# The expert choice of a diffusion step kernel, taken for one head or for two heads in a step

### Which function is being tuned?

```python
def peer(h, w_q, sub_keys, u, v):
    ...
    def block(xb):
        q = (xb @ w_q).astype(jnp.float32).reshape(TOK_BLOCK, PEER_HEADS, 2, PEER_DQ // 2)
        s1 = jnp.einsum('thd,hkd->thk', q[:, :, 0], k1)
        s2 = jnp.einsum('thd,hkd->thk', q[:, :, 1], k2)
        v1, i1 = lax.top_k(s1, PEER_TOPK)
        v2, i2 = lax.top_k(s2, PEER_TOPK)
        cand_s = (v1[..., :, None] + v2[..., None, :]).reshape(TOK_BLOCK, PEER_HEADS, PEER_TOPK * PEER_TOPK)
        cand_i = (i1[..., :, None] * PEER_NKEYS + i2[..., None, :]).reshape(TOK_BLOCK, PEER_HEADS, PEER_TOPK * PEER_TOPK)
        best_s, best_pos = lax.top_k(cand_s, PEER_TOPK)
        idx = jnp.take_along_axis(cand_i, best_pos, axis=-1)
        gate = jax.nn.softmax(best_s, axis=-1)
        ue = u[idx]
        act = jax.nn.gelu(jnp.einsum('td,thkd->thk', xb, ue).astype(jnp.float32), approximate=False)
        ve = v[idx]
        return jnp.einsum('thk,thkd->td', (gate * act).astype(xb.dtype), ve)
```

### What was edited?

`topk` handles two heads per call (`HB` = 2). The searches `top16` are as before, one per row. The grid of sums, the one-hot comparisons, products and sums, and the index arithmetic are issued once for both heads, on operands twice as wide. The grids now lie in the score rows that the pair has used up and in `cand`; two small tiles move into `gl`, so the first call of a unit also waits until TensorE has transposed `gl`. `eh` is raised once per pair, and `chosen_and_read` and GpSimd's wait go by pairs.

```diff
--- before.py
+++ after.py
@@ -37,6 +37,7 @@
 CU = 2
 CV = 2
 WG = 16
+HB = 2
 NG = P // WG
 WCH = 2
 NCU = H * TOPK // CU
@@ -135,7 +136,7 @@
 def choice(p, t):
 
     u = U0[p] + t
-    return [(("topk", u, hh), 7.5) for hh in range(H)] + [(("soft", u), 2)]
+    return [(("topk", u, hh), 15) for hh in range(0, H, HB)] + [(("soft", u), 2)]
 
 
 def spread(a, b, until=1.0):
@@ -162,10 +163,10 @@
     u = U0[p] + t
     heads = choice(p, t)
     share = TOPK // CU
-    out = [heads[0], heads[1]]
-    for hh in range(2, H):
-        out += [(("u", u, c), 2.6) for c in range((hh - 2) * share, (hh - 1) * share)] + [heads[hh]]
-    return spread(out + [heads[H]], beside), [(("u", u, c), 1) for c in range((H - 2) * share, NCU)]
+    out = [heads[0]]
+    for hh in range(HB, H, HB):
+        out += [(("u", u, c), 2.6) for c in range((hh - HB) * share, hh * share)] + [heads[hh // HB]]
+    return spread(out + [heads[-1]], beside), [(("u", u, c), 1) for c in range((H - HB) * share, NCU)]
 
 
 def plan():
@@ -454,16 +455,14 @@
         nb = sb("nb", [P, 2, 1])
         es = sb("es", [P, H])
         ri = sb("ri", [P, H])
-        v16 = sb("v16", [P, 2, TOPK])
-        i16 = sb("i16", [P, 2, TOPK], U32)
-        i16f = sb("i16f", [P, 2, TOPK])
+        v16 = sb("v16", [P, HB * 2, TOPK])
+        i16 = sb("i16", [P, HB * 2, TOPK], U32)
         cand = sb("cand", [P, 2, TOPK * TOPK])
         lt = cand[:, 0, 0:32].rearrange("p (i d g) -> p i d g", i=4, d=2)
-        pos = sb("pos", [P, TOPK], U32)
-        ab = sb("ab", [P, 2, TOPK], U32)
-        abf = sb("abf", [P, 2, TOPK])
+        pos = i16[:, 0:HB, :]
+        ab = sb("ab", [P, 2, HB * TOPK], U32)
         iota16 = sb("iota16", [P, TOPK])
-        pick = sb("pick", [P, 2, TOPK])
+        pick = i16[:, :, :].bitcast(F32).rearrange("p (s h) k -> p s h k", s=2)
         bs = sb("bs", [P, H, TOPK])
         gw = sb("gw", [P, 3, H, TOPK])
         gs = sb("gs", [P, 2, H])
@@ -471,6 +470,8 @@
         eidxT = sb("eidxT", [P, 3, P], I32)
         dot = sb("dot", [P, H * TOPK])
         gl = sb("gl", [P, H * TOPK])
+        i16f = gl[:, 0:HB * 2 * TOPK].rearrange("p (a k) -> p a k", k=TOPK)
+        abf = gl[:, HB * 2 * TOPK:HB * 4 * TOPK].rearrange("p (s n) -> p s n", s=2)
 
 
         acc = ps("acc", [P, D])
@@ -631,8 +632,8 @@
             for n, (u, col, table, _) in enumerate(GATHERS):
                 if table == "peer_u":
                     rows = eidx[:, u % 3, col:col + 1]
-                    if col % TOPK == 0:
-                        pool.wait_ge(C["eh"], H * u + col // TOPK + 1)
+                    if col % (HB * TOPK) == 0:
+                        pool.wait_ge(C["eh"], (H * u + col // TOPK) // HB + 1)
                 else:
                     rows = eidxT[:, u % 3, token(col):token(col) + 1]
                     if col == 0:
@@ -1456,32 +1457,42 @@
                     dve.wait_ge(C["ia"], before(k, "ia"))
                     if u >= 3:
                         dve.wait_ge(C["gv"], H * TOPK * (u - 2))
-                for s in range(2):
-                    top16(v16[:, s], i16[:, s], SS[:, 2 * hh + s, :], cand[:, 1, 0:NK])
-                v.tensor_copy(i16f[:, :, :], i16[:, :, :])
-                cv = cand[:, 0, :].rearrange("p (a b) -> p a b", b=TOPK)
-                link(v.tensor_tensor(cv, v16[:, 0, :].unsqueeze(2).to_broadcast([P, TOPK, TOPK]),
-                                     v16[:, 1, :].unsqueeze(1).to_broadcast([P, TOPK, TOPK]), ALU.add))
-                top16(bs[:, hh], pos, cand[:, 0, :], cand[:, 1, :])
-                v.tensor_scalar(ab[:, 0, :], pos[:, :], 4, None, ALU.logical_shift_right)
-                link(v.tensor_scalar(ab[:, 1, :], pos[:, :], TOPK - 1, None, ALU.bitwise_and))
-                link(v.tensor_copy(abf[:, :, :], ab[:, :, :]))
-                hot = [cand[:, s, :].rearrange("p (a b) -> p a b", b=TOPK) for s in range(2)]
+                    summed = [w for w in range(NU) if PLACE["gelu", w] < k]
+                    if summed:
+                        dve.wait_ge(C["tp"], after(("gelu", summed[-1]), "tp"))
+                grid = [P, HB, TOPK, TOPK]
+                rows = SS[:, 2 * hh:2 * (hh + HB), :].rearrange("p r k -> p (r k)")
+                for r in range(2 * HB):
+                    top16(v16[:, r], i16[:, r], SS[:, 2 * hh + r, :], cand[:, 1, 0:NK])
+                v.tensor_copy(i16f, i16[:, :, :])
+                best = v16[:, :, :].rearrange("p (h s) k -> p h s k", s=2)
+                which = i16f.rearrange("p (h s) k -> p h s k", s=2)
+                link(v.tensor_tensor(rows.rearrange("p (h a b) -> p h a b", a=TOPK, b=TOPK),
+                                     best[:, :, 0, :].unsqueeze(3).to_broadcast(grid),
+                                     best[:, :, 1, :].unsqueeze(2).to_broadcast(grid), ALU.add))
+                for j in range(HB):
+                    top16(bs[:, hh + j], pos[:, j, :], rows[:, j * TOPK * TOPK:(j + 1) * TOPK * TOPK], cand[:, 0, :])
+                posf = pos.rearrange("p h k -> p (h k)")
+                v.tensor_scalar(ab[:, 0, :], posf, 4, None, ALU.logical_shift_right)
+                link(v.tensor_scalar(ab[:, 1, :], posf, TOPK - 1, None, ALU.bitwise_and))
+                link(v.tensor_copy(abf, ab[:, :, :]))
+                hot = [src.rearrange("p (h a b) -> p h a b", a=TOPK, b=TOPK)
+                       for src in (rows, cand[:, :, :].rearrange("p s n -> p (s n)"))]
                 for op in range(3):
                     for s in range(2):
                         if op == 0:
-                            ins = v.tensor_tensor(hot[s], abf[:, s, :].unsqueeze(2).to_broadcast([P, TOPK, TOPK]),
-                                                  iota16[:, :].unsqueeze(1).to_broadcast([P, TOPK, TOPK]), ALU.is_equal)
+                            at = abf[:, s, :].rearrange("p (h k) -> p h k", k=TOPK)
+                            ins = v.tensor_tensor(hot[s], at.unsqueeze(3).to_broadcast(grid),
+                                                  iota16[:, :].unsqueeze(1).unsqueeze(1).to_broadcast(grid), ALU.is_equal)
                         elif op == 1:
-                            ins = v.tensor_tensor(hot[s], hot[s], i16f[:, s, :].unsqueeze(1).to_broadcast([P, TOPK, TOPK]),
-                                                  ALU.mult)
+                            ins = v.tensor_tensor(hot[s], hot[s], which[:, :, s, :].unsqueeze(2).to_broadcast(grid), ALU.mult)
                         else:
-                            ins = v.tensor_reduce(pick[:, s, :], hot[s], AX.X, ALU.add)
+                            ins = v.tensor_reduce(pick[:, s], hot[s], AX.X, ALU.add)
                     link(ins)
-                link(v.tensor_scalar(pick[:, 0, :], pick[:, 0, :], float(NK), float(l * EXPERTS), ALU.mult, ALU.add))
-                v.tensor_tensor(eidx[:, u % 3, hh * TOPK:(hh + 1) * TOPK], pick[:, 0, :], pick[:, 1, :], ALU.add)\
-                    .then_inc(C["eh"], 1)
-                dve.wait_ge(C["eh"], H * u + hh + 1)
+                link(v.tensor_scalar(pick[:, 0], pick[:, 0], float(NK), float(l * EXPERTS), ALU.mult, ALU.add))
+                v.tensor_tensor(eidx[:, u % 3, hh * TOPK:(hh + HB) * TOPK].rearrange("p (h k) -> p h k", k=TOPK),
+                                pick[:, 0], pick[:, 1], ALU.add).then_inc(C["eh"], 1)
+                dve.wait_ge(C["eh"], (H * u + hh) // HB + 1)
 
             def soft(k, u):
```

### What did one profiled run look like?

How to read it: one execution, slowest core, us unless ns; L and a number is a source line. 1 busy time by engine, 2 the same in 40 slices (tenths; PEclk the granted TensorE clock), 3 DMA queues, 4 the chain that set the end, 5 groups by cost and what they waited for, 6 DMA issues and landing times. The chain is left out here.

```text
span 4903.6 us, 51374 instructions
## 1 busy us (share of the span) xinstructions
PE 2893.3 (59%) x18926; PEld 1848.3 (38%) x18926; DVE 2869.8 (59%) x7112; ACT 608.4 (12%) x1307; POOL 2439.5 (50%) x2565
## 2 busy tenths in 40 slices
PE   6759668630766767556677662672076557547125
PEld 6555643420533554344246252351052242232000
DVE  1339772269336754687687558316944874865850
ACT  2211121200101110111011110210010110110000
POOL 0015255034355436654655754544536766766776
PEclk9679778665786579768778985796578567567556
DMA  6459578277699879999999997797769999999999
GB/s 220 146 193 355 217 259 292 83 252 285 216 415 389 330 300 411 367 400 365 399 358 392 406 371 258 289 343 309 282 204 416 398 396 419 398 402 416 403 420 372
DMA packets 447640, 1611.55 MB, mean 329 GB/s; under 512 B 55328, under 2 KB 57760, under 8 KB 445600
## 3 DMA queue, kind: packets, MB, share of 16 engines
q0 software_dynamic: 368640, 1342.34, 70.5%
q1 hardware_dynamic: 78752, 265.93, 14.6%
HBM read 1604.63 MB, written 3.44 MB: 328 GB/s over the span
## 5 line engine op out<-in xcount | busy, mean ns | idle before, releaser
L643 POOL DMA_INDIRECT ring<-in_peer_u,eidx x1280 | 1207.3, 943 | 1545.4 <-DVE dot L1505 773.4
L643 POOL DMA_INDIRECT ring<-in_peer_v,eidxT x1280 | 1231.8, 962 | 896.3 <-PE acc L930 511.7
L1505 DVE CUSTOM_DVE_ANT_0 ring<-ring,acc 128x1024 f32<-128x1024 f32 x1280 | 1498.2, 1217 | 137.3 <-DMA ring<-in_peer_u,eidx 116.2
L930 PE MATMUL acc<-ring,wz 128*32 128x512 f32 x5120 | 845.1, 753 | 419.2 <-DMA ring<-in_peer_v,eidxT 407.4
L930 PEld LDWEIGHTS acc<-ring,wz 128*32 128x32 f32 x5120 | 134.4, 120 | 916.7 <-issue 877.2
L883 PE MATMUL pp<-hT,wring 128*128 128x128 f32 x2560 | 346.8, 297 | 48.7 <-DMA wring<-in_w_q 48.4
L883 PEld LDWEIGHTS pp<-hT,wring 128*128 128x128 f32 x2560 | 327.6, 210 | 109.4 <-DMA wring<-in_w_q 58.5
L685 PE MATMUL tb<-ident,lat 128*128 128x128 f32 (+1 forms) x412 | 101.8, 391 | 409.6 <-DVE lat L1488 392.5
L1446 DVE MAX8 v<-lat 128x8 f32<-128x128 f32 x160 | 47.0, 294 | 457.9 <-ACT lat L970 368.6
L727 PE MATMUL pp<-wring,hT 128*128 128x128 f32 (+1 forms) x2240 | 279.9, 288 | 33.1 <-DMA wring<-in_w_in_tail 18.2
L727 PEld LDWEIGHTS pp<-wring,hT 128*128 128x128 f32 x2240 | 272.5, 204 | 52.8 <-DMA wring<-in_w_in 19.6
(11 more groups left out here) (197 smaller groups left out, 3304.2 us busy)
## 6 DMA issues: line engine op xcount, KB each, us to landing
wring<-in_w_q SPq DMA_DIRECT2D x160, 512.0 KB, 6.6
wring<-in_w_in SPq DMA_DIRECT2D x125, 512.0 KB, 6.6
wring<-in_w_ada SPq DMA_DIRECT2D x96, 512.0 KB, 5.4
wring<-in_w_out SPq DMA_DIRECT2D x80, 512.0 KB, 6.9
ring<-in_peer_u,eidx POOLq DMA_INDIRECT x1280
ring<-in_peer_v,eidxT POOLq DMA_INDIRECT x1280
wkvb<-in_keys SPq DMA_DIRECT2D x5, 1024.0 KB, 8.1
wqb<-in_wqb SPq DMA_DIRECT2D x4, 1152.0 KB, 11.5
```

Source lines behind the costliest of these rows:

```text
L643: pool.indirect_dma_start(ring[:, n % GR, :], None, A[table], bass.IndirectOffsetOnAxis(ap=rows, axis=0),).then_inc(s_g[n % GR], 16)
L930: ins = nc.tensor.matmul(acc[32 * q:32 * q + 32, half * 512:(half + 1) * 512], wz[:, at:at + 32], row[:, half * 512:(half + 1) * 512], sta ...
L1505: v.tensor_tensor_reduce(rows, rows, acc[:, :], 1.0, 0.0, ALU.mult, ALU.add, dot[:, n:n + 1])\
```

### How fast was the old version?

| what | value |
|---|---|
| time, median of 3 runs | 4892.88 us (4891.09 to 4900.07) |
| profiled execution: its own time, span | 4905.44 us, 4903.6 us |
| VectorE busy | 2869.8 us, 59% |
| TensorE matmul busy | 2893.3 us, 59% |
| GpSimd busy | 2439.5 us, 50% |
| gathers (software DMA queue) | 1342.34 MB, 70.5% of 16 DMA engines' span |
| `dots`, VectorE, 1280 columns | 1498.2 us, 1217 ns each |
| granted TensorE clock, mean | 0.729 of full |

### What was expected?

The prediction took VectorE to bound the kernel at the three entries, where the change chiefly acts. 41 us lost at the entries less 14 us given back made it net 27 us slower: 4920 us, range 4890 to 4955.

### What happened to the run time?

Run time went up by 1.2%.

The changed kernel takes 4955.51 us (median of 7 runs, 4943.88 to 4963.84). The kernel before took 4900.51 us in the runs beside it (8 runs, 4891.09 to 4905.93). The ratio is 1.0117, with a 95% interval of 1.0104 to 1.0131: by this ratio the change makes the kernel slower by about 57 us, by the medians 55. The forecast had the direction, 27 us of the size, and a range to 4955, so the median lies half a microsecond above its end.

The account below looks back on a forecast made before the run.

Parts of the forecast that it names:

- where the change acts and in which direction: Entries of units 0, 1 and 6, elsewhere mostly slack: VectorE bounds there; net 27 us slower, slower given 0.71.
- what the merging saves: Choice of a pair on VectorE: thirteen instructions issued once, 17.3 us instead of 19.2; 76 us over 40 pairs, mostly off path.
- the size of the loss at the entries: Entries of units 0, 1 and 6: ring not filled during choices; about 13 us each at 1 and 6, 15 at 0; 41 lost.
- A pair's cycle: Choosing and reading a pair at an entry: 17.3 + 2.5 + 31 x 1.24 + 1.2 = 59.5 us against 55.7, 3.8 more.
- Unit 0 was given 15 us: Entry of unit 0: projection weights share the DMA, which then idles during choices; 15 us lost.
- what is given back: Where two units are chosen beside one peer_v phase: shorter choices return GpSimd's some 10 us standstill and a little more, 14 us.
- The rival that was named: Units 2 to 4: VectorE's saved 76 us count there too and the ring's loss is small; about 4865 us; faster given 0.14.

### Why the kernel became slower, and what the prediction missed

**The main cause.** Units 0, 1 and 6 have no `peer_v` columns of an earlier unit to hide their choice behind, so they choose and read by turns (their "entry"). There the changed kernel chooses two heads, raises one signal, reads all 32 columns of those heads and only then chooses the next two. GpSimd has no index to work on during a choice, so the ring of ten slots into which it fetches is empty when VectorE comes to read. VectorE's waits for `peer_u` columns rise from 116.2 to 202.5 us. With the choice put one pair ahead of the reading and every wide instruction kept, they fall to 123.8 us and the kernel takes 4871.4 us instead of 4955.5: the lost lead costs 84 us, or 78 by the ratios to the kernel before, which ran 6 us slower beside the change. With the order and the signal per pair alone, put into the kernel before without any wide instruction, it takes 4996.3 us against 4894.1. With that order and a signal after each head it takes 4912.0, so most of the loss needs both.

**Right: where the change acts and in which direction.** The forecast read from the three waits of GpSimd for fresh indices that only three units choose on the path, that VectorE bounds them, and that the ring would stand empty during a choice. All of this held; the three waits became twelve.

**Right: what the merging saves.** It was put at 1.9 us per pair, 17.3 us instead of 19.2, from 295 ns for 128 elements and 426 for 256. The pair's choice takes 17.3 us, and a 512-element comparison 682 to 709 ns. VectorE's busy time without `dots` fell by 64 us over the 40 pairs, less than 40 times 1.9, because the 1.9 us are elapsed time and hold the gaps between instructions too. The Trainium skill, page "VectorE: DVE Perf Modes", section "The TRN2 errata — SBUF-src ops pay a fixed extra latency per instruction", gives (N + 151) / 0.96 ns for a tensor_tensor add on 32-bit floats; for 512 elements this is 691 ns, and the 685 ns of the grid of sums agree within 1%.

**Wrong: the size of the loss at the entries, 41 us forecast, 81 measured.** This is the step that failed. How much later the changed kernel is behind each of the three entries than ahead of it gives 36.6 + 21.9 + 22.3 = 81 us between the two profiled spans. The mechanism was right, its price was not, in two parts.

- A pair's cycle was put at 59.5 us against 55.7, so 3.8 us lost. It is 63.8 us, so 8 lost. The first column was assumed 2.5 us after the indices, from 0.94 us of issue and the time of 512 KB at full rate. It was used 4.7 us after them, 4.44 after its issue began, so 2.2 us were missing. Another 2.2 us are in the reading: 32 columns take 41.8 us where 31 x 1.24 + 1.2 = 39.6 had been put, since the columns behind the first come apart by more than a pitch (2.25 us between the first two). At unit 1 and unit 6 the loss was 22 us each, and not 13. The Trainium skill, page "DMA: Bandwidth & Descriptors", section "Anatomy of one DMA — SWDGE (gpsimd) path", fits a DMA issued by GpSimd as 2.0 us plus its bytes at 436 GB/s; by that page a column would be an estimated 3.2 us, nearer than the forecast's 2.5 but below the 4.44 measured from issue to use, which decides.
- Unit 0 was given 15 us and lost 37. There the columns share the DMA engines with projection weights. The next two views show two stretches of 50 us of unit 0 (stretch and its length, busy us of TensorE's matmuls, its weight loads, VectorE, ScalarE and GpSimd, each with its number of instructions, then granted clock, DMA share and GB/s), first before, then after the change:

```profile
400.00:450.00 50.00, 50.00 (x118) 22.15 (x117) 48.63 (x129) 5.46 (x8) 25.51 (x28) 1.00 0.95 369
450.00:500.00 50.00, 50.00 (x379) 44.02 (x378) 48.63 (x129) 5.47 (x8) 25.61 (x28) 1.00 0.99 389
```

```profile
400.00:450.00 50.00, 50.00 (x118) 22.16 (x117) 36.84 (x92) 5.46 (x8) 24.99 (x27) 1.00 0.72 275
450.00:500.00 50.00, 50.00 (x349) 41.49 (x347) 37.75 (x97) 5.46 (x8) 12.48 (x14) 1.00 0.67 252
```

The DMA engines were 95 and 99% busy and fall to 72 and 67%; VectorE falls from 48.6 to 37 us of 50. VectorE waits 41.9 us for columns in unit 0 in 37 pieces, against 23.9 us in 14 pieces in unit 1. Engines that were 95 to 99% busy had next to nothing to spare for making up time in which they had nothing to fetch. That sharing with the weights makes unit 0 dearer is read from these rows; no run took the weights away.

**Wrong by half: what is given back.** 14 us were forecast, from GpSimd's stand of some 10 us behind the phase in which two units are chosen beside one unit's `peer_v` columns. That stand was 10.19 us ahead of column 10 of unit 4 and is 4.65 us after the change, so it gives 5.5. But the trace shows 27 us in all, 10, 7 and 9 over units 2, 3 and 4. The kernel with the pairs' order and signal and no wide instruction makes up 11 us of its lateness in the same units, so they have that much slack. The kernel whose lead was restored isn't late when it comes to them and still draws 18 us ahead there, most likely by its shorter choices. Over the whole kernel, the change with its lead restored is 21 us faster than the kernel before by the ratio, and the lost lead takes 78, which leaves the 57 measured.

**The rival that was named, 4865 us,** is nearly the time of the change with its lead restored, 4871 us. It needed the loss of the ring to be small, and VectorE's 86.3 us of further waits for columns say that it isn't. GpSimd's twelve waits for fresh indices alone don't say so: the kernel with the pairs' order and a signal after each head has twelve as well and is 18 us slower than before.

### What carries over to other kernels?

When a step that produces addresses is made coarser, check how far it stays ahead of the step that uses them. The lead has to cover the prefetch ring during the longer step, or the merged step undoes its own gain: here 1.9 us saved per pair against about 10 us of refilling, while ten columns of lead, as many as the ring has slots, gave back 68 of 84 us. Where the results of a part of the step can be signalled as soon as they exist, that helps too: in the kernel before, put into the pairs' order, it took away 84 of the 102 us that the order and the late signal had cost. Cost an empty ring by the whole time from issue to use and by the slower of the two pitches until the ring is full again, not by the transfer alone; and where the DMA engines were already nearly full, expect the time in which they have nothing to fetch to be lost (read from the rows of unit 0, not tested by a run).

### What did the runs show of the hardware?

A gather of 128 rows of 4 KB, issued by GpSimd with no other gather in flight, is used by VectorE 4.44 us after its issue begins (1076.66 to 1081.10), and 4.62 us in the next pair. Three more gathers are issued before it is used, so this is not the time of a gather by itself. The idle record shows only part of what an empty ring costs: VectorE's `dots` have a pitch of 1.14 us with full slots and 1.24 to 1.25 behind GpSimd, and the tenth of a microsecond doesn't appear as idle time, as each instruction is listed with 1.22 us in both cases. In unit 1 this hides about 3 us per 32 columns beside the waits that are listed.
